# Modulation columns spread over later stages, a weight ring of 8 places, and score products in pairs of row halves

## The chip, the cores and the metric

The kernel runs on one core of one Trainium2 chip. The metric is the device time of one execution in microseconds, median of several executions. The engines are named as in the profile: PE is TensorE (matmuls), DVE is VectorE, ACT is ScalarE, POOL is GpSimd, SP is SyncE, which here only issues DMAs. "SPq" and "ACTq" are the instructions that issue DMAs on those engines.

## The reference, cut to what matters

The input is one sequence of 512 tokens with 1024 features, in float32. Two blocks follow one another, each with two layers. Only the first block matters for the change:

```python
c_act = silu(c)
for l in range(2):
    mod = c_act @ ada_w[l] + ada_b[l]              # 6144 numbers
    sh1, sc1, gt1, sh2, sc2, gt2 = split(mod, 6)
    h = rms_norm(x, norm1_g[l]) * (1 + sc1) + sh1
    p = h @ w_in[l]                                # shifted, decayed, gated: RWKV-7 time mix
    y_a = rwkv7_time_mix(...); y_b = multiscale_pool(...)
    x = x + gt1 * ((gate_a * (y_a @ proj_a) + gate_b * (y_b @ proj_b)) @ w_out)
    h2 = rms_norm(x, norm2_g[l]) * (1 + sc2) + sh2
    x = x + gt2 * ((silu(h2 @ w_gate) * (h2 @ w_up)) @ w_down)
```

The second block (gated linear attention, attention, FFN) is computed by the same helpers and reads its weights through the same ring.

## The kernel before, in words

**Layout.** Features lie on the 128 partitions, tokens along the free axis: `x` is 8 tiles of 128x512. A vector of 1024 features is 8 columns of 128. The modulation of a layer is therefore 48 columns of `mod`: 0 to 7 the shift of norm 1, 8 to 15 its scale, 16 to 23 the gate after `w_out`, 24 to 31 and 32 to 39 shift and scale of norm 2, 40 to 47 the gate after the FFN.

**Weights.** Every product runs as three matmuls in fp32r, high part by high part, low by high and high by low (L373 to L375, L393 to L395 and L418 to L420 are the three places in the code), on 128x128 blocks. Four blocks are a chunk of 256 KB. SP loads chunk s into place s modulo `RING` (12) of `raw` (L2067), once PE has let go of chunk s minus 12. POOL writes the high part to `w_hi` (L2034) and the low part over the raw data (L2036), and PE waits for that. All 1080 chunks go through this ring, in the order in which PE uses them. A token-major product (L687 to L689, ten of them, all in the second block) holds four places until its last matmul.

**Modulation.** DVE computes column m as a product of the rows of `ada_w` (128 x 1024) with `c_act`, summed along the free axis (L1452), so a column costs a pass over 1024 elements. The rows come in pairs (1 MB) by SP, in the same queue as the weights (L2050, `load_ada`); the buffers lie in the arena, in places that are free at that moment. SP issues a pair when its loop over chunks comes to the index in `ada_before`, and first waits until DVE has used the buffer. The order: pairs 0 to 7 of layer 0 before norm 1; pairs 8 to 23 of layer 0 inside the first stage of layer 0, called the preparation here (`ada(2)` and `ada(1)` in `block1`); all 24 pairs of layer 1 in the FFN of layer 0, for which `c_act` is loaded and made again.

**The preparation** of a layer: DVE shifts and scales the products for w, a, g (first three), then per d = 0 to 3 the k tiles (L1488 to L1524), then the r tiles (L1538 to L1554), then the v tiles (L1560, L1562, L1488, L1490). PE makes the products ahead of it, ACT moves them out of PSUM into two `zbuf` buffers, for which it waits for DVE. After the last r tile PE does 32 blocks of side products (the pooling and gate inputs, `fill`), 8 blocks to a bank, and ACT has to empty that one bank each time. ACT takes that up after it has moved the last v tile.

**The time mix** works in 4 chunks of 128 tokens: transposes, 8 score products (one head has 64 features, so two heads share a tile on partitions 0 to 63 and 64 to 127), which DVE masks into `units` (L1667), then a triangular inversion by doubling in 6 levels v = 1 to 6. In a level DVE makes `bm` for both groups g (L1683), PE multiplies (L514), ACT copies (L1083), PE multiplies again (L526, L533), and DVE subtracts into `mi` and `mt` (L1694, L1701). PE does one side block before each L514. Side blocks are 20 per chunk of tokens.

After the time mix come the pooling windows (four sums that POOL computes between two weight chunks), normalization, `proj_a`, `proj_b`, `w_out`, norm 2 and the FFN in two halves of 11 hidden tiles.

Of the kernel before, what the change touches and what calls it, by code (L numbers as in the profile page):

```python
# [25 lines left out]
P = 128  # L26
# [6 lines left out]
RING = 12  # L33
# [79 lines left out]
def emit(nc, known, wstream, ada_slabs, xT, c_rows, cols, consts, rope, inv_count, small, out):  # L113
# [5 lines left out]
    with ExitStack() as ctx:  # L119
# [21 lines left out]
        mod = fixed("mod", [P, 48])  # L141
        gsc = fixed("gsc", [P, 16])
        omk = fixed("omk", [P, 8])
        gate2 = fixed("gate2", [P, 8])
# [6 lines left out]
        def ar(name, kb, shape, dt=F32):  # L151
# [55 lines left out]
        c_act = ar("c_act", 82.25, [P, D])  # L207
        ada_buf = {kb: ar(f"ada_at{kb}", kb, [P, 2, D]) for kb in (0, 8, 16, 24, 32, 40, 48, 56, 72)}

        ada_order = ([(0, m, 8 * m) for m in range(8)] + [(0, 8 + m, 32 if m in (0, 2, 4, 6, 8, 10, 12) else 40)  # L210
                                                              for m in range(16)]
                     + [(1, m, (24, 72)[m % 2]) for m in range(24)])
# [63 lines left out]
        ada_issue = {}  # L276
# [24 lines left out]
        def turn(job):  # L301
            return jobs[job][3] + 1
# [12 lines left out]
        def _(pe):  # L315
# [156 lines left out]
            def wkv_chunk(l, c):  # L472
# [117 lines left out]
            def block1(l):  # L590
# [61 lines left out]
                for m in range(DT):  # L652
                    projection(("wo", l, m), "w_out", l, m, lambda i: ("split_ready", ("mx", l, i)),
                               hi=mx_hi, lo=mx_lo)
                if l == 0:
                    ada_issue[1] = len(chunks)
# [3 lines left out]
                for f in range(2):  # L660
                    for m in range(HALF):
                        mm = f * HALF + m
                        if mm > 1:
                            projection(("fg", l, mm), "w_gu", l, mm, h_in)
                        if mm:
                            projection(("fu", l, mm), "w_gu", l, HT + mm, h_in)
                    for m in range(DT):
# [215 lines left out]
        def _(act):  # L883
# [123 lines left out]
            def block1(l):  # L1007
# [3 lines left out]
                high_parts(("n1", l), lambda i: mod[:, i:i + 1])  # L1011
# [124 lines left out]
                if l == 0:  # L1136
                    act.dma_start(c_act[:], c_rows).then_inc(sem("c_in"), 16)
                high_parts(("n2", l), lambda i: mod[:, 24 + i:25 + i])
                if l == 0:
                    act.wait_ge(sem("c_in"), 16)  # L1140
                    af(c_act[:], c_act[:], ACT.Silu).then_inc(sem("c_ready"), 1)
                    act.wait_ge(sem("c_ready"), passed("c_ready", 1))
# [227 lines left out]
        def _(dve):  # L1370
# [70 lines left out]

            ada_done = [0]

            def ada(pairs):

                for n in range(ada_done[0], ada_done[0] + pairs):
                    l, pair, kb = ada_order[n]
                    buf = ada_buf[kb]
                    dve.wait_ge(sem(f"ada_in{n % 8}"), 16 * (n // 8 + 1))
                    for j in range(2):  # L1450
                        m = 2 * pair + j
                        ins = stt(buf[:, j, :], buf[:, j, :], 1.0, c_act[:], ALU.mult, ALU.mult,  # L1452
                                  accum_out=mod[:, m:m + 1])
                        ins.then_inc(sem("ada_step"), 1)
                        dve.wait_ge(sem("ada_step"), passed("ada_step", (n, j)))
                    m = 2 * pair
                    tt(mod[:, m:m + 2], mod[:, m:m + 2], col1(l, "ada_b", m, 2), ALU.add).then_inc(sem("vector_step"), 1)
                    dve.wait_ge(sem("vector_step"), passed("vector_step"))
                ada_done[0] += pairs

            def block1(l):
                if l == 0:
                    dve.wait_ge(sem("c_ready"), count("c_ready", 0))
                    ada(8)
                    dve.wait_ge(sem("x_in"), 16)

# [15 lines left out]
                normed_inputs(("n1", l), lambda i: gsc[:, i:i + 1], lambda i: mod[:, i:i + 1])  # L1482
# [13 lines left out]
                for d in range(RT):  # L1496
# [30 lines left out]
                    if l == 0:  # L1527
                        ada(1 if d else 2)
# [6 lines left out]
                for d in range(RT):  # L1535
# [20 lines left out]
                    if l == 0:  # L1556
                        ada(2)
                for d in range(RT):
# [63 lines left out]
                for m in range(DT):  # L1622
# [4 lines left out]
                    dve.wait_ge(bank_read(job), turn(job))  # L1627
                    add_square(("n2", l), m - 1)
# [3 lines left out]
                normed_inputs(("n2", l), lambda i: gsc[:, 8 + i:9 + i], lambda i: mod[:, 24 + i:25 + i])  # L1632
# [546 lines left out]
```

## Time and profile before

| | us |
|---|---|
| median of 3 runs | 4382.35 |
| fastest, slowest of them | 4379.94, 4384.35 |
| the profiled execution, its own time | 4382.11 |
| its span | 4380.3 |
| PE, POOL, DVE, ACT busy | 3946.5, 2254.4, 1987.6, 858.8 |

The span is the time from the first to the last instruction; 1.8 us lie around it. The stages of the first block in this execution, read from the timeline: load and norm 1 to 73 us; preparation of layer 0 to 248; its time mix to 531; windows, projections and norm 2 to about 700; its FFN to 1063; preparation of layer 1 to 1239; its time mix to 1517; the end of layer 1 to about 2066. The second block fills the rest. In rows of a timeline the first number is the start, the second the duration, and the bracket at the end tells how long the engine had been idle and who ended that.

### The profile page before, as it was taken

To read this page: it belongs to the slowest core of one execution; us is meant where nothing else is said; L and a number is where in the kernel's file an instruction comes from. 1 tells how busy PE (TensorE), PEld (TensorE's weight loads), DVE (VectorE), ACT (ScalarE), POOL (GpSimd) and SP (SyncE) were. 2 spreads that over 40 slices of the span, in tenths; PEclk is the share of its full clock that TensorE was granted. 3 is DMA by queue.
4 is the path that set the end of the run, shared out by engine and by line. 5 is a ranking of instruction groups with operands and counts; after the bars stand their busy time and mean duration, and the time that the engine had idled before them with its cause. 6 is when DMAs were issued, how large, how long until landed. Compare 5 with 4: busy or idle time off the path is not lost.

```text
span 4380.3 us, 48456 instructions
## 1 busy us (share of the span) xinstructions
PE 3946.5 (90%) x18868; PEld 3184.4 (73%) x18868; DVE 1987.6 (45%) x2679; ACT 858.8 (20%) x1331; POOL 2254.4 (51%) x2214
## 2 busy tenths in 40 slices
PE   6589989999789989999997889999998879899997
PEld 4478768887578767888776657788787666578886
DVE  6963365454854373122344465412344535652124
ACT  2211111001311111001322242100132313420002
POOL 4331087787421086775543435577655433357773
PEclk9799999999899999998998999899989989989998
DMA  5321134453110133332222213233322221223331
GB/s 217 125 80 30 46 125 150 156 174 127 53 46 30 46 123 89 96 97 75 80 70 70 75 49 96 73 97 98 97 68 70 65 82 56 63 82 96 97 96 60
DMA packets 186274, 385.98 MB, mean 88 GB/s; under 512 B 20800, under 2 KB 20928, under 8 KB 179264
## 3 DMA queue, kind: packets, MB, share of 16 engines
q1 hardware_dynamic: 163728, 337.71, 24.8%
q10 hardware_dynamic: 22320, 45.18, 3.0%
q8 instruction: 151, 2.47, 0.2%
q14 instruction: 75, 0.61, 0.0%
HBM read 361.84 MB, written 20.97 MB: 87 GB/s over the span
## 4 chain that ended last, share of the span: by engine, by line
PE 75%; DVE 18%; ACT 4%; issue 2%; DMA 1%; ACTq 0%; SPq 0%; DVEq 0%
PE psum L373 16%; PE psum L375 16%; PE psum L374 16%; PE psum L514 2%; PE psum L440 2%; PE psum L533 2%; PE psum L526 2%; PE psum L393 1%; PE psum L418 1%; PE psum L394 1%; PE psum L395 1%; PE psum L842 1%; DVE units L1667 1%; PE psum L420 1%; PE psum L419 1%
## 5 line engine op out<-in xcount | busy, mean ns | idle before, releaser
L2034 POOL TENSOR_SCALAR w_hi<-raw 128x512 fp32r<-128x512 f32 x1080 | 754.2, 698 | 1755.9 <-DMA raw<-weight_chunks 1754.0
L2036 POOL TENSOR_TENSOR w_lo<-raw,w_hi 128x512 fp32r<-128x512 f32 x1080 | 1466.2, 1358 | 90.1
L373 PE MATMUL psum<-in_hi,w_hi 128*128 128x512 f32 x1968 | 790.1, 401 | 50.8 <-ACT zbuf L1004 31.2
L374 PE MATMUL psum<-in_lo,w_hi 128*128 128x512 f32 x1968 | 774.4, 393 | 0.0
L375 PE MATMUL psum<-in_hi,w_lo 128*128 128x512 f32 x1968 | 773.4, 393 | 0.0
L373 PEld LDWEIGHTS psum<-in_hi,w_hi 128*128 128x128 f32 x1968 | 375.2, 191 | 150.0 <-ACT zbuf L1004 35.9
L374 PEld LDWEIGHTS psum<-in_lo,w_hi 128*128 128x128 f32 x1968 | 375.2, 191 | 84.2 <-issue 7.3
L375 PEld LDWEIGHTS psum<-in_hi,w_lo 128*128 128x128 f32 x1968 | 374.6, 190 | 79.7
L418 PE MATMUL psum<-in_hi,w_hi 128*128 128x512 f32 x576 | 268.4, 466 | 32.0 <-ACT gate_st L978 25.6
L419 PE MATMUL psum<-in_lo,w_hi 128*128 128x512 f32 x576 | 231.5, 402 | 0.0
L420 PE MATMUL psum<-in_hi,w_lo 128*128 128x512 f32 x576 | 231.3, 402 | 0.0
L1972 DVE TENSOR_TENSOR hs<-hs,psum 128x512 f32<-128x512 f32 x44 | 30.2, 687 | 343.0 <-PE psum L375 334.5
L418 PEld LDWEIGHTS psum<-in_hi,w_hi 128*128 128x128 f32 x576 | 112.6, 195 | 73.9 <-ACT gate_st L978 33.9
L1452 DVE SCALAR_TENSOR_TENSOR ada_at<-ada_at,c_act 128x1024 f32<-128x1024 f32 x96 | 155.2, 1617 | 22.6 <-ACT c_act L895 17.6
L1645 DVE TENSOR_TENSOR hs<-hs,psum 128x512 f32<-128x512 f32 x44 | 30.3, 688 | 261.3 <-PE psum L375 246.3
L373 PE MATMUL psum<-hid_hi,w_hi 128*128 128x512 f32 x352 | 136.9, 389 | 0.0
L374 PE MATMUL psum<-hid_lo,w_hi 128*128 128x512 f32 x352 | 136.9, 389 | 0.0
L375 PE MATMUL psum<-hid_hi,w_lo 128*128 128x512 f32 x352 | 136.9, 389 | 0.0
L373 PE MATMUL psum<-h_hi,w_hi 128*128 128x512 f32 x352 | 136.9, 389 | 0.0
L374 PE MATMUL psum<-h_lo,w_hi 128*128 128x512 f32 x352 | 136.9, 389 | 0.0
L375 PE MATMUL psum<-h_hi,w_lo 128*128 128x512 f32 x352 | 136.9, 389 | 0.0
L514 PEld LDWEIGHTS psum<-mi,bm 128*128 128x128 f32 x768 | 102.4, 199 | 46.4 <-issue 40.7
(393 smaller groups left out, 7109.2 us busy)
## 6 DMA issues: line engine op xcount, KB each, us to landing
raw<-weight_chunks SPq DMA_DIRECT2D x1080, 256.0 KB, 2.6
ada_at<-ada_slabs SPq DMA_DIRECT2D x48, 1024.0 KB, 4.9
spill<-gate_st ACTq DMA_DIRECT2D x56, 256.0 KB, 2.7
gin<-spill ACTq DMA_DIRECT2D x32, 256.0 KB, 3.1
mgs<-spill ACTq DMA_DIRECT2D x32, 256.0 KB, 2.7
sml<-small ACTq DMA_DIRECT2D x4, 1024.0 KB, 6.4
spill<-nt ACTq DMA_DIRECT2D x16, 256.0 KB, 2.6
x<-x_in SPq DMA_DIRECT2D x1, 2048.0 KB, 29.8
```

Source lines behind the costliest of these rows:

```text
L373: pe.matmul(bank[:], wh, hi[:, i, :], start=(i == 0), stop=False)
L374: pe.matmul(bank[:], wh, lo[:, i, :], start=False, stop=False)
L375: ins = pe.matmul(bank[:], wl, hi[:, i, :], start=False, stop=(i == len(blocks) - 1))
L418: pe.matmul(bank[:], wh, in_hi[:, k, :], start=(k == 0), stop=False)
L419: pe.matmul(bank[:], wh, in_lo[:, k, :], start=False, stop=False)
L420: ins = pe.matmul(bank[:], wl, in_hi[:, k, :], start=False, stop=(k == DT - 1))
L440: ins = pe.matmul(bank[:, t:t + 1], src[:, t * P:(t + 1) * P], kst[:, K_ONES, 0:1], start=(first and t == 0), stop=last, skip_group_check= ...
L514: ins = pe.matmul(bank[:, j * P:(j + 1) * P], bm[g][:, j, :], mi[g][:, j, :], start=True, stop=True)
L526: ins = pe.matmul(half(bank[:, j * P:(j + 1) * P], LEVELS[v], 0), mt[g][:, j, :], half(gm[g][:, j, :], LEVELS[v], 0), start=True, stop=True)
L1452: ins = stt(buf[:, j, :], buf[:, j, :], 1.0, c_act[:], ALU.mult, ALU.mult, accum_out=mod[:, m:m + 1])
L2034: ts(w_hi[:, slot, :], raw[:, slot, :], 1.0, 1.0, ALU.mult, ALU.mult).then_inc(sem("chunk_hi"), 1)
L2036: ins = tt(w_lo[:, slot, :], raw[:, slot, :], w_hi[:, slot, :].bitcast(F32), ALU.subtract)
```

## The change

1. `RING` goes from 12 to 8 places. The memory pays for three fixed buffers of one column's rows each (`ada_col`, `ADA_RING = 3`), a fixed `c_act`, and `mod` of its own for each layer.
2. Columns 0 to 15 of layer 0 are computed as before (`ada_first`), with one bias addition at the end. All others become single columns of 512 KB in a list `ada_later`: 32 of layer 0, then 48 of layer 1. DVE takes one in levels 2 to 5 of each of the 4 chunks of the time mix (16 per layer), one behind each of the 8 `w_out` products, and in the FFN one or two per hidden tile in layer 0 (24) and one in the first 8 hidden tiles of layer 1. The bias is added once per 8 columns.
3. SP issues the column that replaces column n in its buffer once the chunk with index `ada_at[n]`, the one that PE was about to open at column n's place in the program, has been let go.
4. The score products of the two heads of a tile alternate: b of rows 0 to 63, b of rows 64 to 127, k of rows 0 to 63, k of rows 64 to 127. They need two free banks at the start instead of one.
5. Layer 0 no longer loads `c_act` and makes it again before its FFN, and the copy `gate2` is gone.

```diff
-RING = 12
+RING = 8
+ADA_RING = 3
...
-                for h in range(NH):
-                    name = ("score", l, c, h)
-                    d, rows = h // 2, slice(64 * (h % 2), 64 * (h % 2) + 64)
-                    bank = begin(name, "aux")
-                    rhs = qr[rows, d, :, cs]
-                    pe.matmul(bank[:, 0:256].rearrange("p (a t) -> p a t", a=2), b_f[rows, d, cs], rhs,
-                              start=True, stop=True)
-                    pe.matmul(bank[:, 256:512].rearrange("p (a t) -> p a t", a=2),
-                                        k_f[rows, d, cs], rhs, start=True, stop=True).then_inc(done_sem(name), 1)
-                    close(name)
+                for d in range(RT):
+                    names = [("score", l, c, 2 * d + i) for i in range(2)]
+                    banks = [begin(name, "aux") for name in names]
+                    for j, src in enumerate((b_f, k_f)):
+                        for i, bank in enumerate(banks):
+                            rows = slice(64 * i, 64 * i + 64)
+                            ins = pe.matmul(bank[:, 256 * j:256 * j + 256].rearrange("p (a t) -> p a t", a=2),
+                                            src[rows, d, cs], qr[rows, d, :, cs], start=True, stop=True)
+                            if j:
+                                ins.then_inc(done_sem(names[i]), 1)
+                                close(names[i])
...
                 for v in range(1, len(LEVELS)):
                     last = v == len(LEVELS) - 1
+                    if 2 <= v <= 5:
+                        ada_at.append(len(chunks))
...
+            def ada(columns):
+
+                for n in range(ada_done[0], ada_done[0] + columns):
+                    l, m = ada_later[n]
+                    buf = ada_col[n % ADA_RING]
+                    dve.wait_ge(sem(f"ada_col_in{n % ADA_RING}"), 16 * (n // ADA_RING + 1))
+                    ins = stt(buf[:], buf[:], 1.0, c_act[:], ALU.mult, ALU.mult, accum_out=mods[l][:, m:m + 1])
+                    ins.then_inc(sem("ada_step"), 1)
+                    dve.wait_ge(sem("ada_step"), passed("ada_step", n))
+                    if m % 8 == 7:
+                        part = mods[l][:, m - 7:m + 1]
+                        tt(part, part, col1(l, "ada_b", m - 7, 8), ALU.add).then_inc(sem("vector_step"), 1)
...
-                    if l == 0:
-                        ada(1 if d else 2)
...
-                    if l == 0:
-                        ada(2)
...
-                        if d < RT - 1:
-                            ada(1)
...
+                    ada(1)
                     add_square(("n2", l), m - 1)
...
+                while n < len(ada_later) and s > (32 if n < ADA_RING else ada_at[n - ADA_RING] + RING):
+                    l, m = ada_later[n]
+                    if n >= ADA_RING:
+                        sp.wait_ge(sem("ada_step"), count("ada_step", n - ADA_RING))
+                    src = ada_slabs[l, m // 2][:, m % 2, :]
+                    sp.dma_start(ada_col[n % ADA_RING][:], src).then_inc(sem(f"ada_col_in{n % ADA_RING}"), 16)
                     n += 1
```

**DVE, preparation of layer 0, after the r tile d = 0.** `tmp` at L1552 is the product that the side sum needs, L1538 opens the next d. Before:

```order
L1552 SCALAR_TENSOR_TENSOR tmp<-qr,col,k_f 128x512
L1554 TENSOR_TENSOR qr<-qr,nv 128x512
L1452 SCALAR_TENSOR_TENSOR ada_at_129,mod<-ada_at_129,c_act 128x1024 x2
L1457 TENSOR_TENSOR mod<-mod,col 128x2
L1452 SCALAR_TENSOR_TENSOR ada_at_128,mod<-ada_at_128,c_act 128x1024 x2
L1457 TENSOR_TENSOR mod<-mod,col 128x2
L1538 TENSOR_SCALAR tmp<-tmp 128x512
L1540 RECIPROCAL tmp<-tmp 128x512
```

and now:

```order
L1563 SCALAR_TENSOR_TENSOR tmp<-qr,col,k_f 128x512
L1565 TENSOR_TENSOR qr<-qr,nv 128x512
L1549 TENSOR_SCALAR tmp<-tmp 128x512
L1551 RECIPROCAL tmp<-tmp 128x512
L1553 TENSOR_TENSOR qr<-qr,tmp 128x512
```

Four column passes and two bias additions are gone from this place, and so at each of the four r tiles; the k and v tiles lose theirs in the same way.

**DVE, time mix, level v = 5 of the first chunk of tokens.** `bm`, `mi`, `mt` are as above. Before:

```order
L1683 TENSOR_TENSOR bm_88<-units,kst 128x512
L1683 TENSOR_TENSOR bm_89<-units,kst 128x512
L1694 TENSOR_TENSOR mi_84<-mi_84,psum 128x8x32
L1701 TENSOR_TENSOR mt_82<-mt_82,psum 128x8x32
L1694 TENSOR_TENSOR mi_85<-mi_85,psum 128x8x32
L1701 TENSOR_TENSOR mt_83<-mt_83,psum 128x8x32
```

and now:

```order
L1686 TENSOR_TENSOR bm_92<-units,kst 128x512
L1686 TENSOR_TENSOR bm_93<-units,kst 128x512
L1464 SCALAR_TENSOR_TENSOR ada_col_62,mod_59<-ada_col_62,c_act 128x1024
L1699 TENSOR_TENSOR mi_88<-mi_88,psum 128x8x32
L1706 TENSOR_TENSOR mt_86<-mt_86,psum 128x8x32
L1699 TENSOR_TENSOR mi_89<-mi_89,psum 128x8x32
L1706 TENSOR_TENSOR mt_87<-mt_87,psum 128x8x32
```

One column pass stands between `bm` and the first subtraction; the same in levels 2, 3 and 4.

**SP, its queue from the first of the later columns to the second chunk of tokens.** Before, no modulation rows are issued in the time mix (74 chunks in a row, `L2067 DMA raw<-weight_chunks 128x512 x74`). Now:

```order
L2057 DMA ada_col_62<-ada_slabs 128x1024
L2057 DMA ada_col_63<-ada_slabs 128x1024
L2057 DMA ada_col_64<-ada_slabs 128x1024
L2063 DMA raw<-weight_chunks 128x512 x16
L2057 DMA ada_col_62<-ada_slabs 128x1024
L2057 DMA ada_col_63<-ada_slabs 128x1024
L2063 DMA raw<-weight_chunks 128x512
L2057 DMA ada_col_64<-ada_slabs 128x1024
L2057 DMA ada_col_62<-ada_slabs 128x1024
L2063 DMA raw<-weight_chunks 128x512 x4
```

Three columns stand ready before the time mix. Per chunk of tokens four columns are issued, two and two, with one weight chunk between the pairs. The first of the first pair is the one that level 5 of the same chunk of tokens uses.

## Rows read from the trace of the kernel before

**Rows 1.** The page: span, busy time by engine, chain that ended last

```profile
span 4380.3 us, 48456 instructions
...
PE 3946.5 (90%) x18868; PEld 3184.4 (73%) x18868; DVE 1987.6 (45%) x2679; ACT 858.8 (20%) x1331; POOL 2254.4 (51%) x2214
...
PE 75%; DVE 18%; ACT 4%; issue 2%; DMA 1%; ACTq 0%; SPq 0%; DVEq 0%
```

**Rows 2.** Who waited for whom, POOL: us in total, times, longest us

```profile
POOL w_hi L2034 <- DMA raw<-weight_chunks: 1754.0, 798, 35.0
```

**Rows 3.** Stretches: length, busy us (xinstructions) of PE, PEld, DVE, ACT, POOL, PEclk, DMA

```profile
89.60:223.10 133.50, 81.21 (x289) 59.72 (x287) 124.91 (x168) 28.06 (x36) 45.16 (x32) 0.78 0.36 131
1110.00:1214.20 104.20, 78.42 (x299) 58.87 (x297) 97.02 (x102) 28.11 (x37) 51.86 (x47) 0.88 0.20 61
248.40:530.80 282.40, 256.67 (x1918) 224.72 (x1915) 116.02 (x225) 52.37 (x88) 34.54 (x38) 0.97 0.10 29
1238.80:1517.10 278.30, 254.63 (x1918) 223.03 (x1916) 113.52 (x225) 52.47 (x88) 24.96 (x29) 0.98 0.09 30
662.00:1062.70 400.70, 397.20 (x1759) 329.13 (x1757) 202.36 (x237) 31.29 (x48) 315.43 (x288) 0.99 0.48 158
```

**Rows 4.** VectorE in order of time, layer 0: start us, us, engine line op

```profile
89.64 0.69 DVE L1488 TENSOR_TENSOR k_f<-zbuf 128x512 f32<-128x512 f32 x1 [8.95 <-ACT zbuf L1004]
...
97.21 1.23 DVE L1452 SCALAR_TENSOR_TENSOR ada_at<-ada_at,c_act 128x1024 f32<-128x1024 f32 x1
...
99.94 1.23 DVE L1452 SCALAR_TENSOR_TENSOR ada_at<-ada_at,c_act 128x1024 f32<-128x1024 f32 x1
...
208.04 2.18 DVE L1452 SCALAR_TENSOR_TENSOR ada_at<-ada_at,c_act 128x1024 f32<-128x1024 f32 x1
...
222.30 0.75 DVE L1490 SCALAR_TENSOR_TENSOR v_f<-v_f,col,zbuf 128x512 f32<-128x512 f32 x1
...
248.43 7.30 DVE L1667 TENSOR_TENSOR units<-psum,kst 128x256 f32<-128x256 f32 x16 [1.29 <-PE psum L491]
```

**Rows 5.** Groups by line, 89.6 to 223.1 us: count | busy us, mean ns | idle before

```profile
L1452 DVE SCALAR_TENSOR_TENSOR ada_at<-ada_at,c_act 128x1024 f32<-128x1024 f32 x28 | 41.2, 1470 | 1.0
```

**Rows 6.** VectorE in order of time, layer 1

```profile
1109.99 0.69 DVE L1488 TENSOR_TENSOR k_f<-zbuf 128x512 f32<-128x512 f32 x1 [15.81 <-ACT zbuf L1004]
...
1212.46 1.63 DVE L1490 SCALAR_TENSOR_TENSOR nv<-nv,col,zbuf 128x512 f32<-128x512 f32 x1
...
1238.79 7.30 DVE L1667 TENSOR_TENSOR units<-psum,kst 128x256 f32<-128x256 f32 x16 [4.83 <-PE psum L491]
```

**Rows 7.** TensorE in order of time, end of the first stage of layer 0

```profile
224.41 0.80 PE L418 MATMUL psum<-in_hi,w_hi 128*128 128x512 f32 x1 [10.50 <-ACT gate_st L978]
...
245.66 0.60 PE L480 MATMUL psum<-kst,b_f 128*128 128x128 f32 x4
```

**Rows 8.** All engines, one level of the inversion, layer 0

```profile
346.59 1.42 DVE L1683 TENSOR_TENSOR bm<-units,kst 128x512 f32<-128x512 f32 x2
346.80 0.33 SPq L2067 DMA_DIRECT2D raw<-weight_chunks  x1
...
351.04 0.42 DVE L1694 TENSOR_TENSOR mi<-mi,psum 128x256 f32<-128x256 f32 x1 [3.03 <-PE psum L526]
...
353.74 0.42 DVE L1701 TENSOR_TENSOR mt<-mt,psum 128x256 f32<-128x256 f32 x1 [0.49 <-PE psum L533]
```

**Rows 9.** DMA issues: engine, count, KB each, median us to landing

```profile
raw<-weight_chunks SPq DMA_DIRECT2D x1080, 256.0 KB, 2.6
...
rope_t<-rope ACTq DMA_DIRECT2D x2, 512.0 KB, 3.7
```

**Rows 10.** TensorE in order of time, wait after the score products

```profile
328.01 0.66 PE L502 MATMUL psum<-kst,mt 128*128 128x128 f32 x4 [1.71 <-DVE mt L1679]
```

**Rows 11.** VectorE in order of time, second norm of layer 1

```profile
1683.42 0.18 DVE L1413 RECIPROCAL root<-root 128x4 f32<-128x4 f32 x1 [1.22 <-ACT root L918]
```

**Rows 12.** POOL in order of time, behind a token-major product

```profile
2106.22 0.62 POOL L2034 TENSOR_SCALAR w_hi<-raw 128x512 fp32r<-128x512 f32 x1 [9.66 <-DMA raw<-weight_chunks]
```

More of the change, by code:

```diff
@@ L140, in emit @@
         sml = fixed("sml", [P, 4, 512])
-        mod = fixed("mod", [P, 48])
+        mods = [fixed(f"mod{l}", [P, 48]) for l in range(DEPTH)]
+        c_act = fixed("c_act", [P, D])
+        ada_col = [fixed(f"ada_col{i}", [P, D]) for i in range(ADA_RING)]
         gsc = fixed("gsc", [P, 16])
         omk = fixed("omk", [P, 8])
-        gate2 = fixed("gate2", [P, 8])
         root4 = fixed("root4", [P, NCH])
@@ L205, in emit @@
         mt_ = [ar(f"mt_{i}", 48 + 2 * i, [P, T]) for i in range(2)]
[L207 to L212, printed above, removed]
+        ada_buf = [ar(f"ada_at{i}", 8 * i, [P, 2, D]) for i in range(8)]
+        ada_later = [(0, m) for m in range(16, 48)] + [(1, m) for m in range(48)]
+        ada_at = []
         hid_hi = ar("hid_hi", 0, [P, HALF, T], F32R)
@@ L666, in block1 @@
                             projection(("fu", l, mm), "w_gu", l, HT + mm, h_in)
+                        ada_at.extend([len(chunks)] * ada_in_ffn(l, mm))
                     for m in range(DT):
@@ L1010, in block1 @@
                 norm_root(("n1", l))
[L1011 removed]
+                high_parts(("n1", l), lambda i: mods[l][:, i:i + 1])
                 for n in range(3):
@@ L1135, in block1 @@
                 norm_root(("n2", l))
-                if l == 0:
[L1137 to L1142, printed above, removed]
+                high_parts(("n2", l), lambda i: mods[l][:, 24 + i:25 + i])
                 ffn(l, "f", "hid")
@@ L1440, in normed_inputs, with ada_first @@
                         dve.wait_ge(sem("split_ready"), passed("split_ready", key + (j,)))
-            ada_done = [0]
[L1444 to L1459, printed above, removed]
+            def ada_first():
+                for n in range(8):
+                    dve.wait_ge(sem(f"ada_in{n}"), 16)
+                    for j in range(2):
+                        m = 2 * n + j
+                        ins = stt(ada_buf[n][:, j, :], ada_buf[n][:, j, :], 1.0, c_act[:], ALU.mult, ALU.mult,
+                                  accum_out=mods[0][:, m:m + 1])
+                        ins.then_inc(sem("vector_step"), 1)
+                        dve.wait_ge(sem("vector_step"), passed("vector_step"))
+                tt(mods[0][:, 0:16], mods[0][:, 0:16], col1(0, "ada_b", 0, 16), ALU.add).then_inc(sem("vector_step"), 1)
+                dve.wait_ge(sem("vector_step"), passed("vector_step"))
@@ new lines, in _ @@
+            ada_done = [0]
+            def ada(columns):
[9 more added lines that the diff above has]
+                        tt(part, part, col1(l, "ada_b", m - 7, 8), ALU.add).then_inc(sem("vector_step"), 1)
+                        dve.wait_ge(sem("vector_step"), passed("vector_step"))
+                ada_done[0] += columns
@@ L2040, in _ @@
         def _(sp):
[L2041 to L2055 removed]
             n = 0
             for s in range(len(chunks)):
[L2058 to L2059 removed]
+                if s == 0:
+                    for i in range(8):
+                        sp.dma_start(ada_buf[i][:], ada_slabs[0, i]).then_inc(sem(f"ada_in{i}"), 16)
+                    sp.dma_start(x[:], xT).then_inc(sem("x_in"), 16)
+                while n < len(ada_later) and s > (32 if n < ADA_RING else ada_at[n - ADA_RING] + RING):
[4 more added lines that the diff above has]
+                    sp.dma_start(ada_col[n % ADA_RING][:], src).then_inc(sem(f"ada_col_in{n % ADA_RING}"), 16)
                     n += 1
[L2061 to L2062 removed]
                 if s >= RING:
```

39 lines of the change are left out of this document (11 added, 28 removed).

## The prediction

> **What bounds the kernel now.** I read the page first. PE is busy for 90% of the span, and the chain that ended last is 75% PE and 18% DVE [rows 1]. So a DVE microsecond counts only where PE waits for DVE, and the question is where the columns stand now and where they go. The list of waits comes second: POOL waits 1754 us for weights [rows 2], that is for places of the ring to come free; no row of that list has PE waiting for POOL. Third come the stretches [rows 3]. In the preparation of layer 0, from the first k tile to the second v tile, DVE is busy 124.9 of 133.5 us and PE 81.2. In the time mix PE is busy 256.7 of 282.4 and DVE 116.0; in the FFN PE 397.2 of 400.7. Columns that leave the first stretch leave a path; those that arrive in the other two arrive beside it, if they fit.
>
> **The change part by part.** The sum is made against the profiled execution's own time, 4382.1 (span 4380.3), which is the median of the runs within 0.3 us.
>
> *The preparation of layer 0.* Before the second v tile DVE passes over 28 columns in 41.2 us [rows 5]. A pair starts at 97.21 and the next at 99.94 [rows 4]: 2.73 us with its bias addition, without disturbance. 14 pairs are 14 x 2.73 = 38 us; the passes take 41.2 - 28 x 1.23 = 7 us more than undisturbed ones, so at most 45 us leave. The longest pass is 2.18 [rows 4]. Those 7 us come from POOL, which splits weights at the same time; it keeps doing so. So the lower bound is another row: the same stretch of layer 1 has no columns in it, and goes from 1110.0 to the end of its second v tile, 1212.46 + 1.63 = 1214.1 [rows 6], in 104.2 us. It has three operations of about 0.7 us that layer 0 lacks, so 102.1. 133.5 - 102.1 = 31.4 us. The two bounds differ because POOL executes 47 instructions there against 32 [rows 3]: in layer 0 SP stood behind column transfers and fed POOL little. With SP free, POOL works as in layer 1, so I stay near that end: **-32**, ends -31 and -45.
>
> Here a page bears on it. The passes of one line last 1.23 us or 2.18. The Trainium skill (SBUF — State Buffer, section "SBUF: two separate sides") says that a DVE operation with two SBUF inputs and a POOL operation lock each other out of a shared port for a whole instruction. By that rule the 7 us fall upon the operations that stay, and the time would be 4352 rather than the 4340 that 45 us would give; the trace agrees with it.
>
> *Behind the second v tile.* Two more pairs stand here. They are worth nothing, since DVE is not last: PE resumes its side products 10.50 us late, when ACT has moved that v tile and emptied the bank, and does 24 blocks from 224.41 until 245.66 [rows 7]. Masking starts at 248.43, 25.4 us behind the tile; in layer 1 at 1238.79 [rows 6], 24.7 behind it, after a DVE wait of 4.83. **-1**, ends 0 and -2.
>
> *The time mix of layer 0* takes 282.4 us against 278.3 in layer 1, with POOL busy 34.5 against 25.0 [rows 3], a backlog of splits that slows the first masks. With SP free it should be smaller: **-2**, ends 0 and -4.
>
> *Columns in the levels, 16 in each layer.* DVE is done with `bm` at 346.59 + 1.42 = 348.01 and idles 3.03 us before `mi` [rows 8]. A pass of 1.23, 2.18 at worst, fits: 24 of the 32 are free. Level 5 is different. Its column is issued only when PE lets go of the chunk whose last block is the first side block of that very level. There the weight load is issued at 346.80, with a duration of 0.33 [rows 8], and the column behind it at about 347.2. 512 KB take 3.7 us to land [rows 9], with a weight chunk of 256 KB in front: 350.9 to 351.3. With the pass `mi` starts at 352.2 to 353.5 instead of 351.04. The four subtractions are 4 x 0.42 us in a stretch of 3.12 (351.04 to 354.16), so they catch up 1.4 us; a start up to 352.4 costs nothing. 0 to 1.1 us, eight times; PE, the side block and ACT wait behind it. **+2**, ends 0 and +14 (a landing 0.7 us later still, at each).
>
> *Score products.* DVE masks the 8 heads in 7.30 us [rows 4] without a gap, and PE waits 1.71 us for DVE afterwards [rows 10]; faster products buy nothing. The first head is ready after three products instead of two, and two banks must be free: **+1**, ends -1 and +3 over eight times.
>
> The Trainium skill (TensorE: Matmul & The Clock Gate, section "Part 3: Packing small matmuls") states that matmuls on different row groups run at the same time. By it the first head would be ready no later than now and the sum would be 1 us lower, 4351; I know no row that shows two halves in flight.
>
> *The last column of `w_out`.* It stands between the last x tile and norm 2, where DVE has 1.22 us idle before the root [rows 11]. A pass with its bias addition is 1.5 to 3 us: **+2** over two layers, ends 0 and +4.
>
> *FFN and the rest.* The columns are fewer per tile than before, and DVE is busy for half of the stretch [rows 3]: 0. The reload of `c_act` and the copy lie beside PE's group of products: 0. The front is set by the arrival of x, not by the 16 columns: 0.
>
> *The ring of 8.* In the FFN PE uses 144 chunks (288 POOL instructions) in 400.7 us, 2.78 us each; POOL needs 315.4 / 144 = 2.19 [rows 3]. From release to ready it is 2.6 [rows 9] and 2.2, some 5 us; eight places last 22 us. A token-major product holds four, and POOL gets its next load 9.66 us after its last work [rows 12], about 3 us behind the end of that product; the four other places are 11 us of PE work, against 5. **0**, ends 0 and +5.
>
> Sum: -32 - 1 - 2 + 2 + 1 + 2 = -30, so 4382 - 30 = **4352**.
>
> **The rivals.**
>
> *All of the column time is gained.* POOL's disturbance goes with the columns: -45 in place of -32, 4339. For it: in layer 0 the rest took only 88 us beside them. Against: layer 1 [rows 3].
>
> *The columns come late in the levels.* If level 5 pays 2 us each time and other levels some, with POOL beside the passes, +16 to +26: 4366 to 4376. For it: the issue in the same level. Against: three columns are always ahead of the other levels.
>
> *The ring starves PE, slower than before.* Mechanism: a load or a split that is late by more than 8 places hold makes PE wait where 12 places did not. It decides from 30 us / 1080 chunks = 0.03 us per chunk, or 3 us at each of ten token-major products. If these four places wait for SP and POOL by 6 us each, +60: 4412. Against: the 5 us of the chain stand against 11, and POOL idles 1754 us [rows 2].
>
> *The change does not move what it says*: the column passes are gone from the preparation, but PE takes over as bound there. PE has 81.2 us of work in a stretch of 102 [rows 3], so at most a few us are lost this way; it is in the range.
>
> **How the numbers follow.** The forecast, 4342 to 4364, gets 0.62; the full gain, 4330 to 4342, 0.17; late columns, 4364 to 4380, 0.11; the starved ring 0.06; 0.04 stays for what I don't see. The range for 8 in 10 goes from 4334 to 4370: the forecast, most of the full gain, a third of the late columns. A measurement of this kernel tells 0.2% (9 us) from no change. Faster by more (under 4373.6): 0.62 + 0.17 + 0.08, 0.87. Within 0.2%: 0.06. Slower: 0.07.
>
> **What would show it.** Right: the first k tile to the second v tile of layer 0 in about 102 us, with over 40 POOL instructions; masking 25 us behind that; levels of 7.6 us, with a DVE wait for the column in level 5 alone; the time mix of either layer at 278 to 284; the second block unchanged. Wrong: a PE wait for POOL anywhere; a stretch of 89 us; levels 2 to 4 longer; a second block that is longer by more than 5 us, which would be the ring.

## The result and the profile after

| | before | after |
|---|---|---|
| median of 8 runs, us | 4383.15 (4377.46 to 4386.17) | 4372.34 (4366.30 to 4378.37) |
| ratio, 95% interval | | 0.9973 (0.9963 to 0.9982) |
| the profiled execution's own time, us | 4382.11 | 4371.49 |

The change gains 11 us, where 30 were forecast; the time lies 2 us above the range. The page of the changed kernel (as in [rows 1]):

```profile
span 4369.7 us, 48525 instructions
...
PE 3949.5 (90%) x18868; PEld 3164.4 (72%) x18868; DVE 1940.4 (44%) x2640; ACT 857.5 (20%) x1330; POOL 2234.7 (51%) x2214
...
PE 77%; DVE 16%; ACT 4%; issue 2%; DMA 1%; ACTq 0%; SPq 0%; DVEq 0%
```

The stretches that answer to [rows 3], from the window view with the same columns. They are the first k tile to the end of the second v tile of layer 0, the time mix of layer 0 and of layer 1, and the FFN of layer 0:

```profile
89.50:187.80 98.30, 74.19 (x280) 56.12 (x279) 91.25 (x98) 28.08 (x36) 49.91 (x44) 0.86 0.25 75
212.50:491.80 279.30, 248.91 (x1916) 217.48 (x1916) 133.97 (x259) 51.99 (x87) 32.22 (x37) 0.98 0.18 59
1201.90:1483.80 281.90, 248.66 (x1916) 217.67 (x1916) 134.11 (x259) 51.96 (x87) 32.35 (x37) 0.98 0.18 59
624.30:1029.80 405.50, 401.26 (x1755) 328.54 (x1754) 148.88 (x180) 30.24 (x47) 307.60 (x291) 0.99 0.45 134
```

The preparation takes 98.3 us for 133.5. The time mix of layer 0 takes 279.3 for 282.4, that of layer 1 281.9 for 278.3. The FFN takes 405.5 for 400.7, although DVE is less busy in it than before (149 for 202 us) and PE idles 4.2 us in it for 3.5. PE's own busy time has grown by 4.1 us there, for the same products.

The lead of the changed kernel at the same operation of DVE (time before less time after) shows where it is made and where it goes:

| operation of DVE | before, us | after, us | lead, us |
|---|---|---|---|
| masking, layer 0 | 248.43 | 212.54 | 35.9 |
| `qr` behind the time mix, layer 0 | 532.08 | 493.05 | 39.0 |
| root of norm 2, layer 0 | 696.25 | 658.54 | 37.7 |
| root of norm 1, layer 1 | 1064.95 | 1032.07 | 32.9 |
| masking, layer 1 | 1238.79 | 1201.85 | 36.9 |
| `qr` behind the time mix, layer 1 | 1518.35 | 1485.12 | 33.2 |
| root behind the FFN of layer 1 | 2052.56 | 2025.32 | 27.2 |
| the same in block 2, layer 0 | 3207.38 | 3186.44 | 20.9 |
| the last one | 4364.33 | 4353.71 | 10.6 |

35.9 us are made before the masking of layer 0, about what was forecast (33). From norm 2 of layer 0 to the end 27 us are given back net: 31 lost, against 4 gained in the preparation of layer 1. Most of the loss is in the four FFNs, 4.5 to 5.3 us each. There DVE's order of time shows TensorE's pace. The second of the following fences is the changed kernel, the first the kernel before; each row stands at the end of one down product of 33 matmuls:

```profile
852.48 0.75 DVE L1653 SCALAR_TENSOR_TENSOR x<-psum,gate,x 128x512 f32<-128x512 f32 x1 [6.73 <-PE psum L375]
...
859.96 0.75 DVE L1653 SCALAR_TENSOR_TENSOR x<-psum,gate,x 128x512 f32<-128x512 f32 x1 [6.73 <-PE psum L375]
```

```profile
816.58 0.75 DVE L1656 SCALAR_TENSOR_TENSOR x<-psum,mod,x 128x512 f32<-128x512 f32 x1 [6.98 <-PE psum L379]
...
824.31 0.75 DVE L1656 SCALAR_TENSOR_TENSOR x<-psum,mod,x 128x512 f32<-128x512 f32 x1 [6.97 <-PE psum L379]
```

A tile takes 7.73 us for 7.48, in all FFNs alike, and DVE waits for PE between its rows. Products overlap: one is recorded for about 390 ns, but the next starts 7.48 us / 33 = 227 ns after it before, and 234 ns now. So the pace has changed by the same 7.6 ns by which the mean duration grows in the following groups. The groups by line and shape tell which matmuls are meant (out<-moving operand, stationary operand; count | busy us, mean ns), before and after:

```profile
L374 PE MATMUL psum<-in_lo,w_hi 128*128 128x512 f32 x1968 | 774.4, 393 | 0.0
...
L374 PE MATMUL psum<-hid_lo,w_hi 128*128 128x512 f32 x352 | 136.9, 389 | 0.0
...
L375 PE MATMUL psum<-h_hi,w_lo 128*128 128x512 f32 x352 | 136.9, 389 | 0.0
```

```profile
L378 PE MATMUL psum<-in_lo,w_hi 128*128 128x512 f32 x1968 | 774.4, 393 | 0.0
...
L379 PE MATMUL psum<-h_hi,w_lo 128*128 128x512 f32 x352 | 139.6, 397 | 0.0
...
L378 PE MATMUL psum<-hid_lo,w_hi 128*128 128x512 f32 x352 | 139.6, 397 | 0.0
```

Products that stream `in_hi` or `in_lo` are as they were. Those that stream a tile of the arena (`hid`, `h`, `mx`, `m`, `ao`, `go`, `ya`, `yb`) take longer: in most groups 396 to 398 ns for 389 to 390, with `go` 415 for 408. There are 6 x 352 + 12 x 128 + 6 x 64 = 4032 of them; x 7.6 ns is 31 us, an estimate. The fixed tiles ahead of the arena have two `mod` of 192 bytes for one and no `gate2` of 32 bytes any more, while the four ring places and the new buffers are multiples of 256. The arena, which begins behind all fixed tiles, was at the same offset as `w_hi`, `w_lo` and `in_hi` before, counted in 256 bytes; now it is 160 bytes off.

The list of waits, for the other suspects:

```profile
POOL w_hi L2039 <- DMA raw<-weight_chunks: 1884.0, 823, 35.1
...
SPq L2057 <- DVE ada_col L1464: 111.1, 45, 6.1
```

POOL idles 1884 us for weights where [rows 2] had 1754, and no row has PE waiting for POOL. That speaks against a PE starved by the ring; but SP stands 111 us behind columns.

### The profile page after: what moved, and what is told of

Read it like the earlier page. It is cut to its first block, busy times and chain, and to the rows that moved or that the text cites. A ratio compares the mean times of both kernels' runs of the same rounds, so it can differ in the third digit from the quotient of the medians.

```text
span 4369.7 us, 48525 instructions
## 1 busy us (share of the span) xinstructions
PE 3949.5 (90%) x18868; PEld 3164.4 (72%) x18868; DVE 1940.4 (44%) x2640; ACT 857.5 (20%) x1330; POOL 2234.7 (51%) x2214
## 4 chain that ended last, share of the span: by engine, by line
PE 77%; DVE 16%; ACT 4%; issue 2%; DMA 1%; ACTq 0%; SPq 0%; DVEq 0%
PE psum L377 16%; PE psum L378 16%; PE psum L379 16%; PE psum L521 2%; PE psum L444 2%; PE psum L540 2%; PE psum L422 2%; PE psum L533 2%; PE psum L424 2%; PE psum L423 1%; PE psum L397 1%; PE psum L849 1%; PE psum L398 1%; PE psum L399 1%; DVE units L1670 1%
## 5 line engine op out<-in xcount | busy, mean ns | idle before, releaser
L2039 POOL TENSOR_SCALAR w_hi<-raw 128x512 fp32r<-128x512 f32 x1080 | 739.0, 684 | 1886.6 <-DMA raw<-weight_chunks 1884.0
L521 PE MATMUL psum<-mi,bm 128*128 128x128 f32 x768 | 107.8, 285 | 30.1 <-issue 26.9
```

Of the source, the lines that this page charges most:

```text
L521: ins = pe.matmul(bank[:, j * P:(j + 1) * P], bm[g][:, j, :], mi[g][:, j, :], start=True, stop=True)
L2039: ts(w_hi[:, slot, :], raw[:, slot, :], 1.0, 1.0, ALU.mult, ALU.mult).then_inc(sem("chunk_hi"), 1)
```

## The experiments

Three theories for the 27 us that are given back. **A**: the arena's address. **B**: the ring of 8. **C**: the score pairs, or the column traffic. The first reading of A was that the arena has to start at a multiple of 64 bytes; it was put right twice, to 128 (called A2) and then to a distance between tiles (which the later expectations call theory C, and split into D1 and D2). All edits are to one of the two kernels, named in the label.

### The arena 32 bytes later in the changed kernel

```diff
-        arena = place[0]
+        arena = place[0] + 32
```

> The changed kernel with the arena 32 bytes later, so that it starts at a multiple of 64 bytes again; nothing else moves. Theory A (addresses): the change moved the arena by 160 bytes (one more `mod` of 192, one `gate2` of 32 less), so that each 512-column product whose moving operand lies in the arena takes about 7.7 ns longer, some 3500 times, 27 us. Then the down products of the feed-forward networks return from 7.73 to 7.48 us a tile, each of the four FFNs gets 4.5 to 5.3 us shorter, and the time is 4372 - 27 = 4345 us (4341 to 4350). Theory B (the ring of 8 starves TensorE a little everywhere): addresses do nothing, down products stay at 7.73 us, and the time stays at 4372.

Measured: 4369.9 us, ratio 0.9966 (0.9953 to 0.9979). A failed as it stood: a multiple of 64 bytes isn't enough (the arena is then 192 bytes from its old place, counted in 256). But the products did move, from 396.6 to 394:

```profile
L378 PE MATMUL psum<-hid_lo,w_hi 128*128 128x512 f32 x352 | 138.7, 394 | 0.0
```

### The arena 32 bytes later in the kernel before

```diff
-        arena = place[0]
+        arena = place[0] + 32
```

> The kernel before with its arena 32 bytes later, off a multiple of 64 bytes. Theory A: down products take 7.73 us instead of 7.48, products from `in_hi` and `in_lo` (not in the arena) are unchanged, and the time is 4383 + 27 = 4410 us (4406 to 4415). Theory B: 4383, within 2 us.

Measured: 4406.5 us, ratio 1.0054 (1.0042 to 1.0066), 23 us longer. 32 bytes of address cost that in a kernel that is otherwise untouched, and the group shows where:

```profile
L374 PE MATMUL psum<-hid_lo,w_hi 128*128 128x512 f32 x352 | 139.0, 395 | 0.0
```

### The ring of 8 alone, and the score pairs alone

```diff
-RING = 12
+RING = 8
```

> The kernel before with 8 weight places for 12, everything else as it was; the arena moves by 16384 bytes, a multiple of 64. Theory A: within 3 us of the kernel before, 4383 (4381 to 4387), down products at 7.48 us. Theory B: the ring costs what the change gave back behind the preparation, 27 us: 4410, with down products at 7.73 us.

Measured: 4384.5 us, ratio 1.0003 (0.9993 to 1.0014). The groups and POOL's waits:

```profile
L375 PE MATMUL psum<-h_hi,w_lo 128*128 128x512 f32 x352 | 136.9, 389 | 0.0
```

```profile
POOL w_hi L2034 <- DMA raw<-weight_chunks: 1894.2, 817, 35.1
```

B falls: POOL idles 1894 us, as much as in the changed kernel (1884), and the time stays within 0.15%. The second kernel has the loop over score products of the diff in place of the old one, nothing else:

```diff
-                for h in range(NH):
-                    name = ("score", l, c, h)
...
+                for d in range(RT):
+                    names = [("score", l, c, 2 * d + i) for i in range(2)]
```

> The kernel before with the score products in pairs on the two row halves, nothing else. By the prediction's term: +1 us (-1 to +3) over the eight chunks, 4384. If the pairs and not the addresses or the ring cost what was lost in layer 1's mixing, up to +7: 4390. TensorE's time in them falls by about a third in either case and VectorE's masking keeps its length.

Measured: 4382.2 us, ratio 1.0000 (0.9991 to 1.0008). TensorE now waits 14.1 us ahead of these products, nearly all for DVE's masking:

```profile
L490 PE MATMUL psum<-qr,b_f 64*128 64x256 f32 x128 | 23.0, 431 | 14.1 <-DVE units L1668 13.4 <-ACT tok L1071 0.5
...
L490 PE MATMUL psum<-qr,k_f 64*128 64x256 f32 x128 | 20.9, 392 | 0.0
```

Order of time shows the pace, in the second chunk of tokens. In the kernel before, a head that runs alone has two records of `b_f` and two of `k_f`, and the next head follows 0.91 us later:

```profile
320.14 0.70 PE L489 MATMUL psum<-qr,b_f 64*128 64x256 f32 x2
...
321.05 0.70 PE L489 MATMUL psum<-qr,b_f 64*128 64x256 f32 x2
```

In pairs, two heads take 1.07 us together:

```profile
319.20 0.70 PE L490 MATMUL psum<-qr,b_f 64*128 64x256 f32 x4
...
320.27 0.70 PE L490 MATMUL psum<-qr,b_f 64*128 64x256 f32 x4
```

The kernel before already ran the first four heads of this chunk in twos: it has x4 there, at 317.96 and at 318.93.

### The arena at 256 bytes from where it was

```diff
-        arena = place[0]
+        arena = place[0] + 96
```

> The changed kernel with the arena 96 bytes later, so that it starts at a multiple of 128 bytes, as in the kernel before. A multiple of 64 alone brought a 512-column product from the arena only from 396.6 to 394.1 ns; it is 389 in the kernel before. Theory A2 (a moving operand off a multiple of 128 bytes is slower): 389 ns, down products at 7.48 us, and the time falls by 7.7 ns x 3500 = 27 us to 4345 (4341 to 4350). Theory C (it is the distance between the arena and something that the change moved, such as the column buffers, that counts): the products stay at 394 to 397 ns, time 4368 to 4373.

Measured: 4344.0 us, ratio to the kernel before 0.9918 (0.9902 to 0.9934). The gain is 36 us by the ratio and 40 by the medians, where the change alone gains 11; 160 + 96 = 256. Its page, its groups and DVE's order of time at down products:

```profile
span 4337.2 us, 48525 instructions
...
PE 3918.0 (90%) x18868; PEld 3162.4 (73%) x18868; DVE 1954.1 (45%) x2640; ACT 859.1 (20%) x1330; POOL 2235.7 (52%) x2214
```

```profile
L378 PE MATMUL psum<-hid_lo,w_hi 128*128 128x512 f32 x352 | 136.9, 389 | 0.0
...
L379 PE MATMUL psum<-h_hi,w_lo 128*128 128x512 f32 x352 | 136.9, 389 | 0.0
```

```profile
814.43 0.75 DVE L1656 SCALAR_TENSOR_TENSOR x<-psum,mod,x 128x512 f32<-128x512 f32 x1 [6.73 <-PE psum L379]
...
821.91 0.75 DVE L1656 SCALAR_TENSOR_TENSOR x<-psum,mod,x 128x512 f32<-128x512 f32 x1 [6.73 <-PE psum L379]
```

In this profiled execution, one of the faster of its six, the lead over the kernel before is 36.7 us at the masking of layer 0, 38.5 at norm 2 of layer 0, 38.1 at norm 1 of layer 1, 40.2 at its norm 2, 42.8 in block 2, and 43.2 at the end: nothing is given back. The converse, the kernel before with its arena moved by just the 160 bytes (`arena = place[0] + 160`):

> The kernel before with its arena moved by just what the change moved it, 160 bytes counted in multiples of 256. Theory D1: 396.6 ns for the products from the arena, as in the changed kernel (395.2 with 32 bytes), and 4383 + 27 = 4410 us (4406 to 4414), the whole of what was missing. If the column buffers in the changed kernel were part of it: 395 ns, 4406.

Measured: 4411.2 us, ratio 1.0057 (1.0043 to 1.0070), 25 us longer. The group has the changed kernel's 397 ns, with 12 places, no column buffers and no pairs:

```profile
L374 PE MATMUL psum<-hid_lo,w_hi 128*128 128x512 f32 x352 | 139.6, 397 | 0.0
```

These two settle the arena's place as the cause of what was missing: with it right the columns, the ring and the pairs together give nothing back, and with it wrong the loss is there in a kernel that has none of the three.

### Which addresses meet

The same kernel with all tiles 32 bytes later (`% 64 + 32` where the first place is computed), and with two tiles alone:

> The kernel before with every tile of SBUF 32 bytes later; no distance between two tiles changes. Theory A2 (the address itself counts): the products from `in_hi` and `in_lo`, unchanged so far, take 6 to 8 ns longer as well, 8350 of them, on top of the 23 us that shifting the arena alone cost: 4383 + 23 + 50 to 65 = 4456 to 4471 us. Theory C (distances count): 4383, within 3.

Measured: 4383.3 us, ratio 1.0001 (0.9992 to 1.0009). So it isn't the address but a distance, against my reading A2. Next, `hid_hi` and `hid_lo` alone:

```diff
-        hid_hi = ar("hid_hi", 0, [P, HALF, T], F32R)
-        hid_lo = ar("hid_lo", 40, [P, HALF, T], F32R)
+        hid_hi = ar("hid_hi", 0.03125, [P, HALF, T], F32R)
+        hid_lo = ar("hid_lo", 40.03125, [P, HALF, T], F32R)
```

> The kernel before with `hid_hi` and `hid_lo` alone 32 bytes later (the input of the down products of the first block). Theory A2: their 1056 products take 6 to 8 ns longer, +6.5 to +8 us, 4390 (4389 to 4392); the down products of the second block (`h_hi`, `h_lo`) stay at 389 ns in the same run. If instead a whole-arena effect was at work (VectorE, ScalarE or DMA on shifted tiles): no change in the products, 4383.

Measured: ratio 1.0016 (1.0007 to 1.0025), 7 us by the ratio. Products from `hid` slow down, those from `h` don't:

```profile
L374 PE MATMUL psum<-hid_lo,w_hi 128*128 128x512 f32 x352 | 139.0, 395 | 0.0
...
L375 PE MATMUL psum<-h_hi,w_lo 128*128 128x512 f32 x352 | 136.9, 389 | 0.0
```

```diff
+        place[0] += 32
         w_hi = fixed("w_hi", [P, RING * CHUNK, P], F32R)
...
+        place[0] += 96
         col = fixed("col", [P, NCOL])
```

> The kernel before with `w_hi`, `raw` and `w_lo` 32 bytes later and 96 bytes of padding behind them, so that all else lies at the same offset from a multiple of 128 as before: the stationary operand of most products, and POOL's and the weight DMAs' tiles. If the moving operand alone suffers: 4383, within 3, all products as before. If weight loads suffer too: each of some 13,000 would be longer, hidden behind the product ahead of it for the most part, 0 to +60 us, and up products above 393 ns.

Measured: 4444.1 us, ratio 1.0149 (1.0136 to 1.0162). The weights' place is the other end of the distance: now `in_hi` and `in_lo` suffer too, 399 ns for 393. The padding was to a multiple of 128, so the arena is off as well in this run, 96 bytes from the weights and 128 from `in_hi`; the 60 us (65 by the ratio) hold both.

```profile
L376 PE MATMUL psum<-in_lo,w_hi 128*128 128x512 f32 x1968 | 785.4, 399 | 0.0
...
L377 PE MATMUL psum<-in_hi,w_lo 128*128 128x512 f32 x1968 | 784.9, 399 | 0.0
```

The next two move one of the two weight tiles (`w_lo` with `raw`, on which it lies; then `w_hi`), with padding to the next 256:

> The kernel before with `raw` and `w_lo` alone 32 bytes later, `w_hi` left in place, and padding that keeps the arena at its offset from a multiple of 256. Shifting everything changed nothing, shifting `w_hi`, `raw` and `w_lo` together cost 60 us, so a distance counts. Theory D1: it is that between the moving operand of a product and the weights that TensorE loads for the next product meanwhile. Then of the three products of a block only the one beside which `w_lo` is loaded (the second: `hid_lo` with `w_hi`) gets 5 to 8 ns longer, and the time is 4384 + 60/3 = 4404 (4399 to 4410). Theory D2: it is that between the moving operand and what POOL and the DMAs read and write (`raw`, `w_lo`). Then all three get longer alike, by up to 6 ns, +20 to +60 us, whichever weights are loaded.

Measured: 4443.6 us, ratio 1.0134 (1.0118 to 1.0150).

```profile
L375 PE MATMUL psum<-in_hi,w_hi 128*128 128x512 f32 x1968 | 799.9, 406 | 49.2 <-ACT zbuf L1006 30.2 <-DVE la L1755 15.9 <-ACT hs L1336 1.2
...
L376 PE MATMUL psum<-in_lo,w_hi 128*128 128x512 f32 x1968 | 794.0, 403 | 0.0
...
L377 PE MATMUL psum<-in_hi,w_lo 128*128 128x512 f32 x1968 | 773.2, 393 | 0.0
```

> The kernel before with `w_hi` alone 32 bytes later; `raw` and `w_lo` and all behind them keep their distance to `in_hi` and to the arena, counted in 256 bytes. With `w_lo` alone shifted, the first of the three products of a block took 6 ns longer, the second 11, the third (`hid_hi` with `w_lo`) nothing. If a product suffers from the distance between its moving operand and the weights that are loaded beside it (theory D1), `w_hi` is loaded beside the first and the third: these two get 5 to 11 ns longer and the second nothing. If a product suffers from the distance to its own weights: the first and the second, and the third nothing. +40 to +60 us in either case.

Measured: 4425.3 us, ratio 1.0084 (1.0067 to 1.0102).

```profile
L375 PE MATMUL psum<-in_hi,w_hi 128*128 128x512 f32 x1968 | 800.3, 407 | 51.4 <-ACT zbuf L1006 30.9 <-DVE la L1755 17.3 <-ACT mg L1357 1.3
...
L377 PE MATMUL psum<-in_hi,w_lo 128*128 128x512 f32 x1968 | 785.8, 399 | 0.0
...
L376 PE MATMUL psum<-in_lo,w_hi 128*128 128x512 f32 x1968 | 780.9, 397 | 0.0
```

The kernel before has 401, 393 and 393 ns for the three. With `w_lo` moved they are 5, 10 and 0 longer (from the groups' totals, as the next figures); D2 falls, since POOL and the DMAs run beside all three alike. D1 expected the second alone, and the first is longer too. With `w_hi` moved they are 5, 3 and 6 longer; D1's two are the longest, but the second isn't free, so neither rule of the expectation fits.

> The kernel before with `hid_lo` alone 32 bytes later. If only the distance between a product's moving operand and the weights counts: the 352 products with `hid_lo` take 6 ns longer, 395 ns, and the two with `hid_hi` stay at 389; +2 us. If it is the step from one moving operand to the next: the third product too, +4 us.

Measured: ratio 1.0008 (0.9995 to 1.0021).

```profile
L374 PE MATMUL psum<-hid_lo,w_hi 128*128 128x512 f32 x352 | 139.0, 395 | 0.0
...
L373 PE MATMUL psum<-hid_hi,w_hi 128*128 128x512 f32 x352 | 138.6, 394 | 0.0
...
L375 PE MATMUL psum<-hid_hi,w_lo 128*128 128x512 f32 x352 | 138.1, 392 | 0.0
```

`hid_lo` alone makes all three of its block longer, by 5, 6 and 3 ns. So a product can suffer though its own two operands stand at the same offset, if an operand of its neighbours doesn't; which accesses meet isn't settled.

### After how many bytes it repeats

The kernel before with `arena = place[0] + 128`, and with `arena = place[0] + 256`:

> The kernel before with its arena 128 bytes later: 128 and not 0 from `w_hi`, counted in 256. If distances count by 128 bytes, products from the arena stay at 389 ns; if by 256 or more, they are at 394 to 397 ns and the time is 20 to 27 us longer.

> The kernel before with its arena 256 bytes later. 32, 128 and 160 bytes each made products from the arena 6 to 8 ns longer; the changed kernel with its arena brought to 256 had none of it. If the distance counts in 256 bytes: 389 ns and 4384 us, within 3. If in 512 or more: 394 to 397 ns, 4406.

Measured: 4406.1 us, ratio 1.0047 (1.0029 to 1.0065), with 128, from two executions; 4379.8 us, ratio 0.9997 (0.9984 to 1.0011), with 256.

```profile
L374 PE MATMUL psum<-hid_lo,w_hi 128*128 128x512 f32 x352 | 139.0, 395 | 0.0
```

```profile
L374 PE MATMUL psum<-hid_lo,w_hi 128*128 128x512 f32 x352 | 136.9, 389 | 0.0
```

It repeats after 256 bytes, and not after 128. The distances of the arena tried, in bytes from a multiple of 256: 0 gives 389 ns, 32 gives 395, 128 gives 395, 160 gives 397, 192 gives 394.

### The constants too

```diff
+        place[0] += 32
         kst = fixed("kst", [P, NK, P])
...
-        arena = place[0]
+        arena = place[0] + 64
```

> The changed kernel with the arena at a multiple of 128 bytes from the weights again, and the tiles between `kst` and the arena 32 bytes later too, so that `kst` and `sml` are at a multiple of 128 as well. The products with `kst` are short or of few columns: 4344 as with the arena alone, 3 us less at best.

Measured: 4349.5 us, ratio 0.9918 (0.9905 to 0.9931). The same as with the arena alone. `kst` went from 96 to 128 bytes behind the offset of the weights and the arena, so it stood at an unequal offset in both kernels: what equal offsets would give its products wasn't tried.

## Why the prediction was wrong, point by point

**What failed** is the term "FFN and the rest: 0", and with it "the second block unchanged". I asked of each moved buffer what work it does and when, and never where the tiles behind it come to lie. The products that stream the arena took 7.6 ns more each. The four FFNs got 19 us longer by it, and the other such products add to that. Taking the shift away gained 24 us by the ratios (0.9973 and 0.9918) and 28 by the medians (4372.3 and 4344.0); putting it into the kernel before cost 25. My text had even named the sign, a second block longer by more than 5 us, and read it in advance as the ring. It got 16.6 us longer (the lead falls from 27.2 to 10.6), and the ring has no part in it. The sum of the other terms, -30, stands against -36 in the kernel without the shift (the ratio 0.9918, in two runs; its interval is -29 to -43). Of the difference 3 are the preparation; the rest lies within the interval.

**The preparation of layer 0**, -32 between -31 and -45, was right in kind, a little small: 98.3 us for 133.5 is -35.2. The reasoning behind the choice of the low end held. POOL executed 44 instructions in this stretch against 32 [rows 3] and disturbed the operations that stayed: DVE's `k_f` at 101.11 took 1.66 us where others of that kind take 0.69. "All of the column time is gained" would have been -45, and fell (its time is 4339, as the rivals have it, and not the 4340 given beside the page). So far the rule on the shared port that I took from the Trainium skill (SBUF — State Buffer, section "SBUF: two separate sides") agrees with the trace.

**Behind the second v tile**, -1: 24.7 us for 25.4 until masking (187.83 to 212.54, after a DVE wait of 12.62 for PE). Right.

```profile
187.08 0.75 DVE L1503 SCALAR_TENSOR_TENSOR v_f<-v_f,col,zbuf 128x512 f32<-128x512 f32 x1
...
212.54 7.30 DVE L1670 TENSOR_TENSOR units<-psum,kst 128x256 f32<-128x256 f32 x16 [12.62 <-PE psum L494]
```

**The time mix of layer 0**, with levels and pairs -2 + 1 + 1: it got 3.1 us shorter, and in the aligned kernel 2.0 (211.77 to 493.41). Right in size.

**The columns in the levels**, +2 between 0 and +14. The wait stands just where it was put, in level 5 alone and all eight times. In seven chunks the first `mi` starts 1.6 to 2.3 us later than before, DVE catches up 1.3 of that (the prediction had 1.4), and the level takes 0.2 to 1.0 us longer than its 7.6. The seven chunks as a whole took from 2.1 us less to 1.0 us more. In the last chunk of layer 1 the column lands about 6.4 us after its issue (4.1 is the median):

```profile
1454.35 0.33 SPq L2063 DMA_DIRECT2D raw<-weight_chunks  x1
...
1454.72 1.33 SPq L2057 DMA_DIRECT2D ada_col<-ada_slabs  x2
...
1461.11 1.22 DVE L1464 SCALAR_TENSOR_TENSOR ada_col<-ada_col,c_act 128x1024 f32<-128x1024 f32 x1 [5.56 <-DMA ada_col<-ada_slabs]
...
1462.58 0.42 DVE L1699 TENSOR_TENSOR mi<-mi,psum 128x256 f32<-128x256 f32 x1
```

The rows are SP's issue of the weight chunk, that of two columns one behind the other, and DVE's wait for the first. DVE waits 5.56 us for it, 3.0 to 3.9 in the others, and this level takes 2.7 us longer than before; why the column came late isn't known. The chunk is 73.5 us long for 69.4 (1411.66 to 1485.12, 1448.97 to 1518.35). Of these 4 us, 1.5 lie behind the last level, in a stretch that ran at a granted clock of 0.92 for 1.00 before. In the aligned kernel the same chunk takes 70.2. So the rival "late columns" happened once in eight, not each time. The eight levels together got 5.9 us longer here and 4.4 in the aligned kernel: above the +2 of the term, and within its ends.

**Score products**, +1: alone -1, and 1.0000 with an interval of 0.1% on either side. That two row halves run at the same time, for which I knew no row, the rows show: two heads in 1.07 us for 0.91 each, and the trace of the kernel before had such twos as well, at the start of a chunk. The Trainium skill (TensorE: Matmul & The Clock Gate, section "Part 3: Packing small matmuls") says that matmuls on different row groups run at the same time, and the trace agrees. It brings no time, as [rows 10] had it: DVE's masking keeps its 7.30 us.

**The last column of `w_out`**, +2 over two layers: the lead falls by 1.3 and 1.5 us there, but in part since the `mx` products are slower; in the aligned kernel by 0.2 and 1.5. Right within its ends.

**The ring of 8**, 0: alone 1.0003. Right, and by the reason given: the waiting of POOL grew by 130 us, and PE waits for POOL in no row. The rival of the starved ring, +60, fell.

**The change does not move what it says** fell as well: the columns are gone from the stretch.

In nobody's term: the lead grows by 4.1 us in the preparation of layer 1, though nothing was taken out of it. The windows before its first k tile tell why (columns as in [rows 3], the last but two is PEclk), before and after:

```profile
1095.00:1110.00 15.00, 15.00 (x26) 5.26 (x26) 0.01 (x1) 10.54 (x16) 2.19 (x3) 0.58 0.01 3
```

```profile
1062.00:1073.00 11.00, 11.00 (x35) 5.27 (x35) 0.21 (x1) 10.22 (x16) 1.95 (x3) 1.00 0.01 1
```

PE is busy throughout in both. Before, the granted clock was 0.58 in these 15 us, near the lower of its two levels, 1.2 GHz; in the changed kernel it was 1.00, 2.4 GHz, in the same work. The aligned kernel has it as well (40.7 us from the root to the first k tile for 45.0); the kernel before with the ring of 8 alone doesn't (45.0). But the change isn't needed for it: the kernel before with its arena 160 or 256 bytes later has the 40.7 too, and with 32 or 128 bytes it has 45.4 and 45.0. Each is one profiled execution. So these 4 us can't be booked to the change, and what decides them is open.

## What to carry to other kernels

A change that adds, drops or resizes any buffer moves all that lies behind it. Before costing its work, add up the bytes: if streamed operands and weights no longer stand at the same offset, counted in 256 bytes, each 512-column product in float32r paid 5 to 8 ns here. In this kernel, which TensorE bounds, most of that arrived: 24 to 28 us against a gain of 36. Other types, and weights that stay for several products, weren't tried. Where a planned gain is missing and no wait has grown, compare the mean duration of the same group of matmuls: a few ns on thousands of rows hide below every list of waits. Round the start of each group of operands up to 256 bytes, so that small tiles ahead of it can change freely.

## What the runs showed of the hardware that was not expected

- The duration of a TensorE product with a streamed float32r operand of 128 x 512 depends on where its operands lie relative to one another: 389 ns at equal offsets in 256 bytes, 394 to 397 with the streamed tile off by 32, 128, 160 or 192 bytes. With `w_lo` off by 32 from the rest, one of the three products of a block took 403 ns for 393. All tiles moved together cost nothing (1.0001).
- Moving `w_lo` alone by 32 bytes cost 58 us in 4386. The Trainium skill (TensorE: Matmul & The Clock Gate, section "Step-by-step: what each phase is for") says that loading the next tile's weights takes no SBUF read bandwidth from the running matmul, because there are two read ports. With all offsets equal no row here speaks against it. With `w_lo` moved, the two products of a block that don't read `w_lo` got longer (406 ns for 401, 403 for 393), and the one that does stayed at 393. So something beside a product's own operands costs it time, and the measurement decides; whether it is that load isn't shown.
- The same work ran at a granted clock of 0.58 in one profiled execution and 1.00 in another, worth 4 us, and what decides it is open.
